# Other loads and another order of work for the first context tile of a transformer layer on eight cores

**Profile.** The page is one execution under the profiler, slowest core; times in us unless marked ns, Lnnn a source line. Parts: engine busy times, 40 slices in busy tenths (PEclk is TensorE's granted clock), DMA queues, the critical chain, the costliest instruction groups (busy, mean ns, idle before and its releaser), DMA issues.

```text
span 2257.5 us, 39094 instructions; the slowest of 8 cores (2248.8 to 2257.5 us)
## 1 busy us (share of the span) xinstructions
PE 2098.9 (93%) x13431; PEld 1235.1 (55%) x13535; DVE 923.5 (41%) x2108; ACT 791.3 (35%) x1425; POOL 278.4 (12%) x373
## 2 busy tenths in 40 slices
PE   2899999999998888888798899999999999999999
PEld 1444444444655445444355566666666666666665
DVE  3344343341167877788755433333333333100000
ACT  2455554443577777777632310101010101000000
POOL 1000000000011233322333300000000000000000
PEclk9999999999999999999889999999999999999999
DMA  7843434426336555554159544433355532345551
GB/s 173 187 127 110 126 108 130 119 84 127 85 66 104 104 104 99 99 104 76 39 137 201 148 75 75 76 73 66 68 100 101 101 72 42 91 122 137 136 117 51
DMA packets 95312, 234.80 MB, mean 104 GB/s; under 512 B 14096, under 2 KB 47376, under 8 KB 88464
## 3 DMA queue, kind: packets, MB, share of 16 engines
q0 software_dynamic: 28224, 119.55, 30.3%
q1 hardware_dynamic: 66896, 112.74, 16.4%
HBM read 308.26 MB, written 43.53 MB: 156 GB/s over the span
## 4 chain that ended last, share of the span: by engine, by line
PE 78%; DMA 8%; DVE 5%; issue 4%; ACT 3%; POOL 1%; DVEq 0%; SPq 0%; ACTq 0%; another core or an unknown queue 0%; POOLq 0%
PE pS L1258 14%; PE bk L1242 14%; PE bk L576 10%; PE pS L571 9%; PE pS L1230 7%; PE bk L1230 7%; DMA x_keep<-reg 4%; PE bk L682 4%; PE pS L584 2%; DMA reg<-x_ctx 2%; DVE reg L996 2%; PE pS L602 2%; PE bk L527 1%; DVE big L1009 1%; PE bk L650 1%
## 5 line engine op out<-in xcount | busy, mean ns | idle before, releaser
L1242 PE MATMUL bk<-hown,big 128*128 128x364 bf16 (+1 forms) x2112 | 346.0, 317 | 0.0
L1258 PE MATMUL pS<-reg,mix 128*128 128x364 bf16 (+1 forms) x2112 | 324.6, 317 | 0.0
L1258 PEld LDWEIGHTS pS<-reg,mix 128*128 128x128 bf16 x2112 | 206.7, 98 | 117.8
L1242 PEld LDWEIGHTS bk<-hown,big 128*128 128x128 bf16 x2112 | 206.7, 98 | 117.8
L1283 ACT ACTIVATE big<-big 128x360 f32<-128x360 f32 x132 | 66.6, 505 | 572.2 <-DVE big L1326 567.5
L682 PE MATMUL bk<-hown,reg 128*128 128x390 bf16 (+1 forms) x1152 | 240.1, 320 | 3.0 <-DMA reg<-w_inc 2.9
L571 PE MATMUL pS<-mix,reg 128*128 128x512 bf16 x999 | 231.2, 380 | 1.7 <-issue 0.4
L576 PE MATMUL bk<-reg,mix 128*128 128x512 bf16 x1000 | 224.3, 381 | 1.3
L1230 PE MATMUL pS<-hown,big 128*128 128x364 bf16 (+1 forms) x1056 | 173.0, 317 | 1.1 <-ACT hown L1268 1.1
L824 ACT ACTIVATE reg<-pS 128x1024 bf16<-128x1024 f32 (+3 forms) x209 | 171.9, 823 | 3.7 <-PE pS L605 1.9
L1230 PE MATMUL bk<-hown,big 128*128 128x364 bf16 (+1 forms) x1056 | 173.0, 317 | 0.0
(11 more groups left out here) (144 smaller groups left out, 2323.5 us busy)
## 6 DMA issues: line engine op xcount, KB each, us to landing
reg<-x_ctx SPq DMA_DIRECT2D x32, 1024.0 KB, 5.6
big<-w_gatec POOLq DMA_DIRECT2D x44, 512.0 KB, 5.0
big<-w_upc POOLq DMA_DIRECT2D x44, 512.0 KB, 7.0
mix<-w_downc POOLq DMA_DIRECT2D x16, 1408.0 KB, 12.2
reg<-w_inc POOLq DMA_DIRECT2D x40, 512.0 KB, 8.0
reg<-x_ownT SPq DMA_DIRECT2D x16, 544.0 KB, 5.6
x_keep<-reg SPq DMA_DIRECT2D x16, 544.0 KB, 7.2
hown<-x_keep SPq DMA_DIRECT2D x16, 544.0 KB, 5.5
```

The lines of the kernel that those rows point to most:

```text
L1242: ins = pe.matmul(pC[k % 2][:, :n], lhsT=wu[f % 3][:, kc, :], rhs=hb[:, kc, T0:T0 + n], start=kc == 0, stop=kc == 15)
L1258: ins = pe.matmul(pS[ct][:, :n], lhsT=wd[mo % 3][:, f, :], rhs=aT[:, f, T0:T0 + n], start=f == 0, stop=f == NF - 1)
```

**Timings so far.**

| what | value |
|---|---|
| time, median of 3 runs | 2265.19 us (2260.72 to 2510.01) |
| time of the profiled execution | 2259.32 us |
| its span (slowest core, core 4) | 2257.5 us |
| TensorE (PE) busy | 2098.9 us, 93% of the span |
| VectorE (DVE) / ScalarE (ACT) busy | 41% / 35% |
| TensorE busy in 0 to 50 us | 7.46 us |
| DMA busy share, 10 to 20 / 20 to 30 / 30 to 40 us | 0.90 / 0.51 / 0.63 |
| DMA busy share, 40 to 80 us | 1.00 to 1.03 |

**Task.**

```python
hn = rmsnorm(x, g_norm1)
proj = hn @ w_in
q, k, v, gb, gc, hc = jnp.split(proj, [...])
q = rmsnorm(q.reshape(B, T, N_HEADS, HEAD_DIM), g_q)
k = rmsnorm(k.reshape(B, T, N_HEADS, HEAD_DIM), g_k)
...
o_attn = stick_breaking_blocks(q, k_all, v_all, P)     # attention, heads of group A
o_conv = gb * conv(gc * hc)                            # gated convolution, group B
x = x + concat(rmsnorm(o_attn), rmsnorm(o_conv)) @ w_out
x = x + (silu(h2 @ w_gate) * (h2 @ w_up)) @ w_down     # h2 = rmsnorm(x, g_norm2)
```

**Patch.** The first four blocks get a buffer each (two in `xs`, two in the space of the second `hT`), and are all asked for at once. The weights are all asked for as soon as the first block is in. Each piece of `wv` gets a semaphore of its own. The keys of heads 0 to 2 of the first tile are computed block by block, 128 columns at a time. The four blocks of the second tile are squared, summed and normalised from job 6 to job 15, where the fifth had its first events ahead of job 0.

```diff
+        xs += [mixf[:, 8192 + i * 4096:12288 + i * 4096].bitcast(F32).rearrange("p (k t) -> p k t", t=128) for i in range(2)]
...
-        for a in range(4, NP):
-            put(max(4 * a - 18, -1), "sq", a)
+        for a in range(4, 8):
+            put(2 * a - 2, "sq", a)
+            put(2 * a, "ss", a)
+            put(2 * a, "r", a)
+            put(2 * a, "h0", a)
+            put(2 * a + 1, "h1", a)
+        for a in range(8, NP):
+            put(4 * a - 18, "sq", a)
             put(4 * a - 16, "ss", a)
...
+        def slot(a):
+            return a if a < 4 else a % 2
...
             def load_x(a):
-                if a >= 2:
-                    sp.wait_ge(s_h, a - 1)
+                if a >= 4:
+                    sp.wait_ge(s_h, a - 1 if a >= 6 else a - 3)
...
-            load_x(0)
-            load_x(1)
+            for a in range(4):
+                load_x(a)
             for J in range(-1, NJ + 2):
+                if J in (4, 5):
+                    load_x(J)
...
-                    if what == "h1" and a + 2 < NP:
+                    if what == "h1" and 6 <= a + 2 < NP:
                         load_x(a + 2)
...
+            pool.wait_ge(s_x[0], 16)
             for h in range(8):
-                if h == 0:
-                    pool.wait_ge(s_x[0], 16)
-                if h == 1:
-                    pool.wait_ge(s_x[1], 16)
-                if h == 2:
-                    pool.wait_ge(s_x[1], 32)
                 pool.dma_start(out=wk[h], in_=d["w_inc"][8 + h]).then_inc(s_wk[h], 16)
...
-            for what, a in ev[-1]:
-                if what == "ss":
-                    sums(a)
             pend = []
+            sums(0)
+            for i in range(4):
+                if i < 3:
+                    sums(i + 1)
+                pe.wait_ge(s_h, i + 1)
+                for h in range(3):
+                    if i == 0:
+                        pe.wait_ge(s_wk[h], 16)
+                    for k in range(16):
+                        if k == 8 and pend:
+                            key_sums(*pend.pop(0))
+                        ins = pe.matmul(pK[h][:, i * 128:(i + 1) * 128], lhsT=wk[h][:, k, :], rhs=hT[0][:, k, i * 128:(i + 1) * 128],
+                                        start=k == 0, stop=k == 15)
+                    if i == 3:
+                        ins.then_inc(s_K, 1)
+                        pend.append((h, 512))
             for J, (kind, t, a) in enumerate(jobs):
+                if J < 3:
+                    continue
...
-                if kind == "V" and t == 0 and a[1:] == (0, 0):
-                    pe.wait_ge(s_wv[a[0]], 32)
...
+                        if kind == "V" and t == 0 and a[1:] == (0, 0) and k % 8 == 0:
+                            pe.wait_ge(s_wv[2 * a[0] + k // 8], 16)
```

More of the change, by code:

```diff
@@ L201, in stage_all, with x_in @@
             put(4 * a - 14, "h1", a)
+        def slot(a):
+            return a if a < 4 else a % 2
+        def x_in(a):
+            return 16 if a < 4 else 16 * ((a - 4) // 2 + 2)
         def cols(a):
             return 64 if a == 28 else 128
-        s_c0 = sem("cs0"); s_c1 = sem("cs1"); s_gq = sem("gq"); s_x = [sem("x0"), sem("x1")]; s_wk = [sem(f"wk{i}") for i in range(8)]; s_wv = [sem("wv0"), sem("wv1")]
+        s_c0 = sem("cs0"); s_c1 = sem("cs1"); s_gq = sem("gq"); s_x = [sem(f"x{i}") for i in range(4)]; s_wk = [sem(f"wk{i}") for i in range(8)]; s_wv = [sem(f"wv{i}") for i in range(4)]
         s_wq = [sem(f"wq{i}") for i in range(8)]
@@ L311, in load_x @@
             def load_x(a):
-                if a >= 2:
-                    sp.wait_ge(s_h, a - 1)
+                if a >= 4:
+                    sp.wait_ge(s_h, a - 1 if a >= 6 else a - 3)
                 t, i = whose[a]
                 src = d["x_ctx"][4 * t + i] if t < 8 else d["x_smp"][:, :, :]
-                sp.dma_start(out=xs[a % 2][:, :, :cols(a)], in_=src).then_inc(s_x[a % 2], 16)
+                sp.dma_start(out=xs[slot(a)][:, :, :cols(a)], in_=src).then_inc(s_x[slot(a)], 16)
             def store_k(J):
@@ L414, in a_pool @@
                 for j in range(2):
-                    pool.dma_start(out=wv[i][:, j * 8:(j + 1) * 8, :], in_=d["w_v"][i][:, j * 8:(j + 1) * 8, :]).then_inc(s_wv[i], 16)
+                    pool.dma_start(out=wv[i][:, j * 8:(j + 1) * 8, :], in_=d["w_v"][i][:, j * 8:(j + 1) * 8, :]).then_inc(s_wv[2 * i + j], 16)
             for t in range(8):
@@ L727, in event @@
                 if what == "sq":
-                    act.wait_ge(s_x[a % 2], 16 * (a // 2 + 1))
+                    act.wait_ge(s_x[slot(a)], x_in(a))
                     if a >= 1:
                         act.wait_ge(s_ss, a)
-                    act.activation(out=xsq[:, :, :n], in_=xs[a % 2][:, :, :n], func=AF.Square).then_inc(s_xq, 1)
+                    act.activation(out=xsq[:, :, :n], in_=xs[slot(a)][:, :, :n], func=AF.Square).then_inc(s_xq, 1)
                 if what == "r":
@@ L874, in event @@
                     dst = hT[t % 2][:, k, i * 128:i * 128 + n] if t < 8 else hown[:, k, 1040:1104]
-                    ins = dve.scalar_tensor_tensor(out=dst, in0=xs[a % 2][:, k, :n], scalar=g1T[:, k:k + 1],
+                    ins = dve.scalar_tensor_tensor(out=dst, in0=xs[slot(a)][:, k, :n], scalar=g1T[:, k:k + 1],
                                                    in1=rbx[a % 2][:, :n], op0=ALU.mult, op1=ALU.mult)
```

**After the run.** Run time stayed within half a per cent, down by 0.37%.

| what | before | after |
|---|---|---|
| time, median of the executions | 2262.99 us | 2254.28 us |
| ratio, with its 95% interval | | 0.9963 [0.9948, 0.9978] |
| span of the profiled execution | 2257.5 us | 2252.0 us |
| tile 1 begins (first full key job after the first values), core 4 | 125.08 us | 118.40 us |
| the same, mean of the 8 cores | 123.3 us | 116.8 us |

The kernel is 0.37% faster, 8.4 us of 2263 (5 to 12 us by the interval), where the forecast's sum was 21 to 22 us. (The highest values, 2510 and 2615 us, belong to disturbed executions, which the ratio leaves out.)

A forecast was written before the change was run, and what follows sets the result against it. It took the kernel to be bound by arrival of inputs where the change acts, and by the tensor engine from the second context tile on; 19 us plus 2 made 21 to 22 us of gain, giving 2243 us, range 2232 to 2258.

The forecast's parts named there:

- the forecast's sum: Gain in the stretch before tile 1: 19 us, plus 2 for the clock and a shorter second wait, 21 to 22 us.
- the head decides, and its first part: Before tile 1, at 125.1 us, waits cost time; first keys were to run near 28 us instead of 53.8.
- the third key would end 19 us earlier: Last of the first three keys, before tile 1: to end near 46 us instead of 65.
- the keys by block: First three keys as 12 groups of 16 narrow matmuls: 12.6 us against 10.9, about 1.7 us added.
- all weights in by about 75 us: Weights asked for from 11 us on, needing 50 us of the engines, in before the second half of the values.
- what is saved in the head comes out at the end: From tile 1 on the engine hardly waits, so savings before it should reach the end in full.
- the step that block 4, asked for near 50 us, takes 13 to 20 us: Ahead of the first values: the fifth block holds them some 5 us, about the earlier loss, at most a few less.
- the forecast 5 us: Wait of the first values for the fifth block of x, some 5 us.
- The expected shorter stay at the low clock: Sums before tile 1 no longer run at the low clock, 1.87 against 1.05 us: 2 us with a shorter second wait.

**Why the prediction was wrong.**

The forecast was 2243 us in a range of 2232 to 2258, from a sum of 21 to 22 us of gain. The time fell by 8.4 us to 2254.28 (ratio 0.9963 [0.9948, 0.9978]): inside the range and on the forecast side, and less than half of the gain. Blocks are numbered from 0, so that block 4 is the fifth.

**Right: the head decides, and its first part.** The prediction said that the third key would end 19 us earlier once block 4's sums stood no longer ahead of the keys. The sums of the third key moved from 67.36 to 49.65 us, 17.7 us. It priced the keys by block at 1.7 us of extra work, 12.6 us for the twelve groups; the groups were busy for 15.6 us, as the first ones took 1.86 us each instead of 1.05. But with the keys of the first tile computed whole again and all else kept, the third key's sums ran at 50.31 us and the kernel took 2251.71 us (0.9966 of before), so that part neither cost nor brought anything that can be measured in the time. It forecast all weights in by about 75 us; their queue ran empty at about 72.

**Right: what is saved in the head comes out at the end.** Tile 1 began 6.5 us earlier in the mean of the cores, the mean of their spans fell by 5.5 (2252.5 to 2247.0), and the time by 8.4 us, an interval of 5 to 12.

**Wrong: the step that block 4, asked for near 50 us, takes 13 to 20 us and costs no more than was lost there before.** Block 4 was asked for at 51.17 us and took 25.1 us. And the prediction's sum had no term for the key stores, which had been slow before too but cost TensorE next to nothing: the first one, of 64 KB, took 17.6 us now and 16.8 before, but was asked for only 1.6 us ahead of the third key's sums instead of 4.0. So the fifth key stood without a store buffer, its PSUM bank stayed full and TensorE idled 4.23 us. The trace of the kernel before had the warning: VectorE stood 5.42 and 7.11 us for such stores there. A further 5.05 us went on block 4, and 3.88 us on block 6, which waits for block 4's buffer. That the wait for block 4 came out at the forecast 5 us is luck, since TensorE was already late by the key store: with that wait taken away it was 10.70 us. So 13.2 us of idle time stood in place of 6.5. The expected shorter stay at the low clock turned round too: with three idle times in place of one, the granted clock of this stretch was 0.88 instead of 0.94, and TensorE was busy for 55.6 us instead of 50.8. Some 1.1 of these 4.8 us are block 4's sums, which were only moved behind the keys and which the sum of the forecast had as gone. From the third key's sums to tile 1 the kernel took 68.75 us instead of 57.7, which gave back 11.0 of the 17.7 us.

**The main cause of the small gain** is thus that SyncE's transfers of 48 to 76 us, the key stores and block 4, are slow while the weights stream in. Four runs show it. With the value weights held back until block 4 was in, the block landed in 8.2 us instead of 25.1 and the first key stores in 2.2 instead of 20.0. With blocks 4 and 5 asked for near 30 us in buffers of their own and eight store buffers for the first tile's keys, neither transfer held an engine, the work from the third key's sums to tile 1 ran at a granted clock of 1.00 and kept TensorE busy for 49.3 us instead of 55.6, tile 1 began at 103.0 us and the kernel took 2241.45 us (0.9915 [0.9899, 0.9930]), close to the time that had been forecast for the change alone. With the store buffers alone it stayed at 2253.65 us (0.9963), as the wait just moved on to block 4; with the early blocks alone it took 2249.34 us (0.9952), as the key stores still held VectorE for 10.07 and 12.06 us.

**Why they are slow** is a matter of turns, not of bytes. In 57 to 60 us the weights' queue moved 64 packets and SyncE's 64, yet 0.43 and 0.04 MB. Block 4 stood behind two keys' stores: each key is stored in rows of 1 KB and of 0.5 KB, 576 packets for the two keys, and a packet of 0.5 KB took SyncE's queue the same turn as one of 8 KB. With the block asked for 3 us earlier and ahead of those stores, block 5 with it and everything else equal, it landed in 14.2 us, and SyncE's queue moved 0.40 MB instead of 0.04 in 57 to 60 us. The price was an even later store: TensorE then waited 14.9 us for the fifth key, and the time stayed (2255.63 us, 0.9973). With eight store buffers added to that, the price was gone too and the kernel took 2243.98 us (0.9921).

**What the bytes set.** Fast transfers alone bring nothing either: holding the value weights back made block 4 and the stores fast and gained nothing (2254.47 us, 0.9975), since the unused DMA time came back as 7.3 us of waits for weights and 5.2 us for block 6. The order has to fill the DMA engines and still let the small, urgent transfers through.

What stays open: with the early blocks alone tile 1 began 6.9 us earlier than in the changed kernel and the mean of the cores' spans was 6.1 us shorter, but the ratio of the slowest cores' times fell by only 0.0011, within the intervals. So the size of that gain in the metric is not settled.

**What to carry to other kernels.**

When a stream of large loads is asked for all at once, price every other transfer of that stretch by its packets and those ahead of it in its queue, one turn for each beside the large stream, and not by its bytes at full rate. Stores with short rows cost the most for their bytes, and whatever stands behind them in the same queue waits too. Ask for the next urgent load ahead of such stores, and give the stores enough buffers that no engine waits for their landing; here each alone brought 3 us at most, and both together 9 to 11. And when a wait is taken away, look for the next one in the same stretch before adding up the gain: three waits stood in a row here.

**What was unexpected of the hardware.**

- Two queues with work share the DMA engines by packets: 64 to 64, 60 to 59 and 59 to 58 in three stretches of 3 us, with ten times the bytes on one side. The same request for 1 MB took 25.1, 14.2 and 8.2 us, by what stood ahead of it in its queue and beside it in the other.
- A key store of 64 KB takes 2.2 us to land with the other queue empty and 20.0 us with it full, nearly as long as the 25.1 us of the 1 MB load behind it.
- A new request of SyncE's queue had no packet on the engines for 3 us while the weights' queue was full (asked for at 48.0 us, no packet before 51). With that queue empty the first packets of a request at 47.8 us came before 48.6.
- The granted clock fell to its lower level in each of the three idle times between 62 and 101 us (4.23, 5.05 and 3.88 us), and was still at 0.50 behind them, from 67 to 72 us for one: eight matmuls took 3.57 us after the 4.23 us of idle, where eight at full clock take 1.89.
